# State-space scan chain with its running value in a PSUM bank, and the taps' kernels in a bank of the turned taps

## The chip, the cores and the metric

The kernel runs on one core of a Trainium2 chip. The metric is the device time of one execution in microseconds (us). Engines are named as in the profile: PE (matrix multiply; PEld is its weight load), DVE (vector), ACT (scalar), POOL (GpSimd) and SP (which here issues DMAs; its queue is SPq). SBUF is the working memory. PSUM is the memory of eight banks that PE writes into; a bank holds 512 fp32 numbers in each of 128 partitions. In the program `bank[0]` to `bank[7]` are these eight banks.

## The reference

The reference is a stack of six blocks on a sequence of 512 tokens of width 1024. The change touches one of them, the state-space ("s5") mixer, cut here to what matters:

```python
def _s5_mixer(h, w_in, log_dt, lambda_re, lambda_im, b_re, b_im, c_re, c_im, d_skip, w_glu, w_out):
    u, z = jnp.split(h @ w_in, 2, axis=-1)                 # 1024 + 1024 columns
    ...
    # 64 groups of 16 channels, 64 complex states each: x[t] = a * x[t-1] + (bb @ u[t])
    bu_re = jnp.einsum('gpc,bkgc->bkgp', bb_re, u_c)
    bu_im = jnp.einsum('gpc,bkgc->bkgp', bb_im, u_c)
    ar, ai, sr, si = lax.associative_scan(_complex_affine_combine, (a_re, a_im, bu_re, bu_im), axis=1)
    ...
    y = jnp.einsum('gcp,bkgp->bkgc', cr32, xr) - jnp.einsum('gcp,bkgp->bkgc', ci32, xi)
    ...
    y = jax.nn.gelu(y + d_skip * u)
    ga, gb = jnp.split(y @ w_glu, 2, axis=-1)
    return (ga * jax.nn.sigmoid(gb) * jax.nn.silu(z)) @ w_out
```

## The kernel before

**The large products.** Each weight tile of 128 x 1024 comes by DMA into one of four buffers `raw` (issued on SPq, L127 and L135), is rounded into `whi` by a DVE cast (`split_tile`, L171), and its remainder `wlo` is made on POOL (L163, in the s5 stage L2474). PE then runs 24 matmuls of 128x512 for the tile: `whi` and `wlo` against the high and low parts of the activations. `whi` and `wlo` have two buffers each, so the cast of a tile waits until PE is done with the tile two places back (`tile_done`).

**The s5 stage.** Eight tiles of w_in give `u`. SP rearranges each of them with 16 small DMAs (`sp_blocks`, L145), which put it into `sz` in blocks of every fourth token; between these SP issues the `raw` loads of the next weight tiles (L127). The eight tiles of `z` are multiplied inside the loop below, a quarter of a tile (6 matmuls) at a time (`product_beside`, L595 to L597).

The loop has 16 steps g; two steps (an even g and the odd one after it) belong to one of eight channel tiles f = g // 2. For each step five pieces of work run on PE, written out by hand in `pe_s5`:

- **inputs** (L2511, 8 matmuls): `bu` of step g+1 into `bank[2]` or `bank[3]`.
- **lags** (L2521, only odd g, 8 matmul records of 128x512 or less): the four shortest taps straight from `su`, into `bank[6]`. They need `xk`, which ACT copies from the kernels' bank (L2645).
- **states** (L2534, 32 small matmuls): the output of step g-1 from its states `sx`, into `bank[6]`. They wait for DVE (`s_xim`).
- **turned taps** (L2484, even g, 8 transposes) of tile f+1 into `bank[4]` and `bank[5]`, copied out by ACT (`act_turned_taps`, L2626) into `bt`; or **kernels** (L2495 and L2497, odd g) of tile f+1 into `bank[7]`, copied out by ACT (`act_kernels`, L2645).
- two quarters of a `z` tile, 12 matmuls.

In the order of step g on PE: lags (odd g), states of step g-1, inputs of step g+1, turned taps (even g) or kernels (odd g), 12 product matmuls.

DVE computes **the chain** of a step (`s5_chain`, L2379 to L2397, nine instructions in a row): turn the inputs by a table (`e_r`, `e_i`), scan with `tensor_tensor_scan`, turn back, and write the states `sx`. `a` and `b` are the SBUF tiles `sp_` and `sb_`. After an odd chain DVE casts the next weight tile (L171); after an even chain it makes the low part `yl` of the output of the tile before (`s5_lo`, L2367). POOL makes the tables `se` of each step (six instructions, L2464 to L2471), then, for even g, `wlo` of a `z` tile (L2474). `act_decay` (L2634) makes the scan's factors `dk`.

Of the kernel before, what the change touches and what calls it, by code (L numbers as in the profile page):

```python
# [9 lines left out]
ALU = mybir.AluOpType  # L10
# [37 lines left out]
def build(nc, A, out, names=tuple(s[0] for s in STAGES)):  # L48
# [5 lines left out]
    with ExitStack() as ctx:  # L54
# [3 lines left out]
        def sem(name):  # L58
            return ctx.enter_context(nc.semaphore(name))

        psum = ctx.enter_context(nc.psum_tensor("bank", [P, 8, S], F32))
        bank = [psum[:, b, :] for b in range(8)]
# [110 lines left out]
        def product(pe, par, to, rhs_hi, rhs_lo, chunks, first, last, before=None):  # L173

            for k in range(chunks):
                if before is not None:
                    before(k)
                w_h, w_l = whi[:, par, k * P:(k + 1) * P], wlo[:, par, k * P:(k + 1) * P]
                pe_h, pe_l = rhs_hi(k), rhs_lo(k)
                nc.tensor.matmul(to, w_h, pe_h, start=first and k == 0, stop=False)  # L180
                nc.tensor.matmul(to, w_h, pe_l, start=False, stop=False)  # L181
                last_mm = nc.tensor.matmul(to, w_l, pe_h, start=False, stop=last and k == chunks - 1)  # L182
            return last_mm
# [347 lines left out]
        e_r = sem("e_r")  # L531
# [1557 lines left out]
        dk = (ssq, lnv)  # L2089
# [23 lines left out]
        s_bt = sem("s_bt")  # L2113
        s_k = sem("s_k")
        s_kd = sem("s_kd")
# [4 lines left out]
        s_r = sem("s_r")  # L2120
        s_v = sem("s_v")
        s_q = sem("s_q")
# [236 lines left out]

        STEPS5 = 2 * KC  # L2360
        GLU = (0, 1, 2, 3)
        TURN, KERN = (4, 5), 7

        def s5_lo(dve, f):

# [3 lines left out]
        def s5_chain(dve, g):  # L2369

            a, b = sp_[:], sb_[:]
            e_r, e_i = (se[:, g % 2, c:c + 1, :].broadcast_to([P, 2, 2 * KB]) for c in range(2))
            bu = bank[2 + g % 2].rearrange("p (c t) -> p c t", c=2)
            in_pairs = lambda x: x.rearrange("p c (o t) -> p c o t", o=2)
            dve.wait_ge(s_bu, g + 1)
            dve.wait_ge(s_e, 6 * g + 6)
            if g:
                dve.wait_ge(s_xim, g)
            nc.vector.tensor_tensor(a, bu, e_r, ALU.mult)  # L2379
            nc.vector.tensor_tensor(b, bu, e_i, ALU.mult).then_inc(s_free, 1)  # L2380
            dve.wait_ge(s_free, g + 1)
            nc.vector.tensor_tensor(a[:, 0, :], a[:, 0, :], b[:, 1, :], ALU.add).then_inc(s_r, 1)
            nc.vector.tensor_tensor(a[:, 1, :], a[:, 1, :], b[:, 0, :], ALU.subtract).then_inc(s_r, 1)
            dve.wait_ge(s_r, 2 * g + 2)
            dve.wait_ge(s_dk, 2 * g + 2)
            nc.vector.tensor_tensor_scan(b.rearrange("p c t -> p (c t)"), dk[g % 2][:], a.rearrange("p c t -> p (c t)"), 0.0,  # L2386
                                         ALU.mult, ALU.add).then_inc(s_v, 1)
            dve.wait_ge(s_v, g + 1)
            nc.vector.tensor_tensor(a, b, e_r, ALU.mult).then_inc(s_q, 1)  # L2389
            dve.wait_ge(s_q, 2 * g + 1)  # L2390
            nc.vector.tensor_tensor(b, b, e_i, ALU.mult).then_inc(s_q, 1)  # L2391
            dve.wait_ge(s_q, 2 * g + 2)
            if g >= 2:
                dve.wait_ge(s_y, g - 1)
            pairs = [in_pairs(x) for x in (a, b)]
            nc.vector.tensor_tensor(sx[:, g % 2, 0, :, 1:], pairs[0][:, 0], pairs[1][:, 1], ALU.subtract)
            nc.vector.tensor_tensor(sx[:, g % 2, 1, :, 1:], pairs[0][:, 1], pairs[1][:, 0], ALU.add).then_inc(s_xim, 1)  # L2397

# [78 lines left out]
        def pe_taps_turn(pe, f):  # L2477

            pe.wait_ge(s_xb, 2 * f + 2)
            if f:  # L2480
                pe.wait_ge(s_bt, 2 * f)
            for c in range(2):
                for q in range(4):
                    mm = nc.tensor.transpose(bank[TURN[c]][:, q * P:(q + 1) * P], xb[:, c, q].rearrange("p r h -> p (r h)"), ident)  # L2484
                mm.then_inc(s_tr, 1)

        def pe_kernels(pe, f):

            pe.wait_ge(s_xc, 3 * f + 3)
            if f:  # L2490
                pe.wait_ge(s_kd, 4 * f)
            for q in range(4):
                rows = slice(32 * q, 32 * q + 32)
                for c in range(2):
                    nc.tensor.matmul(bank[KERN][rows, 0:LB * 32], xb[:, c, q, LB - 1, :], xc[:, f % 2, 0:LB, c, rows],  # L2495
                                     start=c == 0, stop=False)
                mm = nc.tensor.matmul(bank[KERN][rows, 0:32], ident[:, rows], xd[:, rows], start=False, stop=True)  # L2497
            mm.then_inc(s_k, 1)
# [39 lines left out]
        def pe_s5(pe):  # L2538
            t0, o0 = T0["s5_in"], O0["s5_in"]

            def input_tile(j):
                pe.wait_ge(w_lo, t0 + j + 1)
                pe.wait_ge(acc_free[j % 2], (o0 + j) // 2 + 1)
                product(pe, j % 2, acc[j % 2][:], lambda k: xh[:, k, :], lambda k: xl[:, k, :],
                        KC, True, True).then_inc(tile_done, 1)

            products_from_norm(pe, "s5_in", ORDER[N_S5])
            for j in range(4, 7):
                input_tile(j)
            pe_taps_turn(pe, 0)  # L2550
            pe_kernels(pe, 0)
            input_tile(7)
            pe_inputs(pe, 0)
            for g in range(STEPS5):
                f = g // 2
                if g % 2:
                    pe_lags(pe, f)
                if g:
                    pe_states(pe, g - 1)
                if g + 1 < STEPS5:  # L2560
                    pe_inputs(pe, g + 1)
                if f + 1 < KC:
                    if g % 2 == 0:
                        pe_taps_turn(pe, f + 1)
                    else:
                        pe_kernels(pe, f + 1)
                for part in range(2):
                    product_beside(pe, "s5_in", 8, 0, 4, 4 * f + 2 * (g % 2) + part)
            t0, o0 = T0["s5_glu"], O0["s5_glu"]

            def glu(t, chunks):
                for k in chunks:
                    if t < 2:
                        pe.wait_ge(s_gl, k + 1)
                    w_h, w_l = whi[:, t % 2, k * P:(k + 1) * P], wlo[:, t % 2, k * P:(k + 1) * P]
                    nc.tensor.matmul(bank[GLU[t % 4]][:], w_h, yh[:, k, :], start=k == 0, stop=False)  # L2576
                    nc.tensor.matmul(bank[GLU[t % 4]][:], w_h, yl[:, k, :], start=False, stop=False)  # L2577
                    mm = nc.tensor.matmul(bank[GLU[t % 4]][:], w_l, yh[:, k, :], start=False, stop=k == KC - 1)  # L2578
                return mm

            for t in range(2):
                pe.wait_ge(w_lo, t0 + t + 1)
                pe.wait_ge(acc_free[t], (o0 + t) // 2 + 1)
                glu(t, range(KC - 1))
                if t == 0:
                    pe_states(pe, STEPS5 - 1)
            for t in range(2):
                glu(t, (KC - 1,)).then_inc(tile_done, 1)
            for t in range(2, 16):
                pe.wait_ge(w_lo, t0 + t + 1)  # L2590
                if t < 4:
                    pe.wait_ge(s_free, STEPS5)
                pe.wait_ge(acc_free[t % 2], (o0 + t) // 2)
                glu(t, range(KC)).then_inc(tile_done, 1)
            pe_residual(pe, "s5_out", ORDER[N_FINAL], lambda k: pe.wait_ge(s_ol, k + 1), rhs=[(lambda k: gh[:, k, :], lambda k: gl[:, k, :])])
# [24 lines left out]
        def act_turned_taps(act, f):  # L2620

            for c in range(2):
                act.wait_ge(s_tr, 2 * f + c + 1)
                if f:
                    act.wait_ge(s_bu, 2 * f)
                nc.scalar.activation(bt[:, 4 * c:4 * c + 4, :].rearrange("p j s -> p (j s)"), bank[TURN[c]][:],  # L2626
                                     ACT.Copy).then_inc(s_bt, 1)
# [33 lines left out]
        def act_s5(act):  # L2661
            t0, o0 = T0["s5_in"], O0["s5_in"]
            for j in range(KC):
# [5 lines left out]
                if j == 5:  # L2669
# [1 line left out]
                    act_taps_in(act, 0)  # L2671
                    act_taps_out(act, 0)
                    act_decay(act, 0)
            act_turned_taps(act, 0)
            act_kernels(act, 0)
            act_taps_in(act, 1)
            act_decay(act, 1)
# [71 lines left out]
        def _(act):  # L2749
# [4 lines left out]
            for key, name in blocks:  # L2754
# [17 lines left out]
                if name == "s5":  # L2772
                    act_s5(act)
                    out_stage = "s5_out"
# [225 lines left out]
```

## Time and profile before

| | us |
|---|---|
| time of one execution, median of 3 runs | 2107.71 (2105.72 to 2107.86) |
| the profiled execution: its own time | 2108.85 |
| the profiled execution: its span, first to last instruction | 2107.1 |
| PE busy | 1991.7 (95% of the span) |
| DVE busy | 1148.8 (55%) |
| POOL busy | 810.9 (38%) |
| ACT busy | 607.4 (29%) |

The span is divided into stages with different limits, so shares over the whole span say little of one stage. The loop of the s5 stage, which the change touches, lies between about 523 and 666 us, some 7% of the span. What bounds it is read from that stretch alone: who waits, and for whom, and how long a pair of steps takes.

### The profile page before, as it was taken

To read this page: it belongs to the slowest core of one execution; us is meant where nothing else is said; L and a number is where in the kernel's file an instruction comes from. 1 tells how busy PE (TensorE), PEld (TensorE's weight loads), DVE (VectorE), ACT (ScalarE), POOL (GpSimd) and SP (SyncE) were. 2 spreads that over 40 slices of the span, in tenths; PEclk is the share of its full clock that TensorE was granted. 3 is DMA by queue.
4 is the path that set the end of the run, shared out by engine and by line. 5 is a ranking of instruction groups with operands and counts; after the bars stand their busy time and mean duration, and the time that the engine had idled before them with its cause. 6 is when DMAs were issued, how large, how long until landed. Compare 5 with 4: busy or idle time off the path is not lost.

```text
span 2107.1 us, 26825 instructions
## 1 busy us (share of the span) xinstructions
PE 1991.7 (95%) x9916; PEld 1562.5 (74%) x9916; DVE 1148.8 (55%) x2072; ACT 607.4 (29%) x1164; POOL 810.9 (38%) x420
## 2 busy tenths in 40 slices
PE   7999999787998996999999999999899999999999
PEld 4877777566777874666668888888578778888887
DVE  6748998576996434555465444522443355445411
ACT  3125566222553113454432111100332222111100
POOL 2441221244774443222224444444233334444444
PEclk9789999999999998999999999999999999999999
DMA  4520010111201222111112222233222222222231
GB/s 163 157 91 31 31 41 31 61 69 54 79 31 51 92 98 77 59 61 60 60 51 92 100 98 91 100 105 105 72 70 70 79 71 92 100 92 97 100 128 72
DMA packets 55300, 167.64 MB, mean 80 GB/s; under 512 B 8080, under 2 KB 16144, under 8 KB 54816
## 3 DMA queue, kind: packets, MB, share of 16 engines
q1 hardware_dynamic: 47904, 155.22, 21.3%
q10 hardware_dynamic: 7296, 11.08, 1.8%
q8 instruction: 65, 1.06, 0.2%
q14 instruction: 35, 0.29, 0.0%
HBM read 157.88 MB, written 2.10 MB: 76 GB/s over the span
## 4 chain that ended last, share of the span: by engine, by line
issue 40%; PE 32%; POOL 15%; DVE 10%; SPq 2%; ACT 0%; POOLq 0%; DMA 0%; DVEq 0%; ACTq 0%
POOL wlo L163 14%; PE bank L180 7%; PE bank L182 7%; PE bank L181 6%; SPq L145 2%; DVE prob L1628 2%; DVE ssb L1615 1%; PE bank L2576 1%; PE bank L2578 1%; PE bank L2577 1%; DVE sb__134 L2391 1%; DVE sb__134 L2386 1%; PE bank L1260 1%; PE bank L1285 1%; DVE sp__133 L2389 1%
## 5 line engine op out<-in xcount | busy, mean ns | idle before, releaser
L163 POOL TENSOR_TENSOR wlo<-raw,whi 128x1024 fp32r<-128x1024 f32 x252 | 606.5, 2407 | 990.4 <-DVE whi L171 990.4
L171 DVE CAST whi<-raw 128x1024 fp32r<-128x1024 f32 x288 | 203.4, 706 | 430.0 <-PE bank L182 235.3
L180 PE MATMUL bank<-xh,whi 128*128 128x512 f32 x704 | 277.0, 393 | 9.3 <-POOL wlo L163 9.3
L181 PE MATMUL bank<-xl,whi 128*128 128x512 f32 x704 | 275.9, 392 | 0.0
L182 PE MATMUL bank<-xh,wlo 128*128 128x512 f32 x704 | 275.6, 391 | 0.0
L595 PE MATMUL bank<-xh,whi 128*128 128x512 f32 x424 | 177.3, 418 | 1.5 <-POOL wlo L163 1.5
L597 PE MATMUL bank<-xh,wlo 128*128 128x512 f32 x424 | 165.9, 391 | 0.0
L596 PE MATMUL bank<-xl,whi 128*128 128x512 f32 x424 | 165.3, 390 | 0.0
L180 PEld LDWEIGHTS bank<-xh,whi 128*128 128x128 f32 x704 | 133.5, 190 | 38.3 <-POOL wlo L163 10.6
L181 PEld LDWEIGHTS bank<-xl,whi 128*128 128x128 f32 x704 | 133.6, 190 | 27.8
L182 PEld LDWEIGHTS bank<-xh,wlo 128*128 128x128 f32 x704 | 133.4, 190 | 28.0
L180 PE MATMUL bank<-ghi,whi 128*128 128x512 f32 x352 | 136.9, 389 | 0.0
L181 PE MATMUL bank<-glo,whi 128*128 128x512 f32 x352 | 136.9, 389 | 0.0
L182 PE MATMUL bank<-ghi,wlo 128*128 128x512 f32 x352 | 136.9, 389 | 0.0
L1676 POOL TENSOR_TENSOR wlo<-raw,whi 128x1024 fp32r<-128x1024 f32 x20 | 47.2, 2359 | 154.8 <-DVE whi L171 154.8
L595 PEld LDWEIGHTS bank<-xh,whi 128*128 128x128 f32 x424 | 79.7, 188 | 27.9 <-issue 13.4
L597 PEld LDWEIGHTS bank<-xh,wlo 128*128 128x128 f32 x424 | 79.6, 188 | 17.8
L596 PEld LDWEIGHTS bank<-xl,whi 128*128 128x128 f32 x424 | 79.9, 188 | 16.3 <-issue 2.2
L1628 DVE TENSOR_SCALAR prob<-prob,gsig,stat 128x128 f32<-128x128 f32 (+3 forms) x128 | 87.2, 723 | 2.3
L477 DVE TENSOR_TENSOR upad<-bank,rstd 128x512 f32<-128x512 f32 x44 | 30.5, 692 | 102.4 <-PE bank L182 87.4
L224 ACT ACTIVATE bank<-h 128x512 f32<-128x512 f32 x42 | 25.2, 602 | 209.7 <-DVE h L401 200.9
L490 DVE TENSOR_TENSOR bank<-bank,rstd 128x512 f32<-128x512 f32 x44 | 30.8, 700 | 99.5 <-PE bank L182 94.2
(384 smaller groups left out, 4030.9 us busy)
## 6 DMA issues: line engine op xcount, KB each, us to landing
raw<-in_weights_dram SPq DMA_DIRECT2D x288, 512.0 KB, 3.2
h<-in_x_dram SPq DMA_DIRECT2D x2, 1024.0 KB, 7.5
sz<-su SPq DMA_DIRECT2D x128, 16.0 KB, 1.8
out_dram<-h ACTq DMA_DIRECT2D x4, 512.0 KB, 2.6
etab<-in_even_tables_dram ACTq DMA_DIRECT2D x1, 1730.0 KB, 6.4
x_kh<-kvc_h ACTq DMA_DIRECT2D x2, 256.0 KB, 3.6
x_kl<-kvc_l ACTq DMA_DIRECT2D x2, 256.0 KB, 7.1
x_vh<-kvc_h ACTq DMA_DIRECT2D x2, 256.0 KB, 7.1
```

The costliest lines, as they stand in the source:

```text
L145: sp.dma_start(sz[32 * r:32 * r + 32, j, q * P:(q + 1) * P], su[32 * q:32 * q + 32, j, r * P:(r + 1) * P]).then_inc(s_ub[j % 4], 16)
L163: nc.gpsimd.tensor_tensor(wlo[:, s % 2, :], raw[:, s, :], whi[:, s % 2, :].bitcast(F32), ALU.subtract).then_inc(w_lo, 1)
L171: nc.vector.tensor_copy(whi[:, t_of_4 % 2, :], raw[:, t_of_4, :]).then_inc(w_hi, 1)
L180: nc.tensor.matmul(to, w_h, pe_h, start=first and k == 0, stop=False)
L181: nc.tensor.matmul(to, w_h, pe_l, start=False, stop=False)
L182: last_mm = nc.tensor.matmul(to, w_l, pe_h, start=False, stop=last and k == chunks - 1)
L490: nc.vector.tensor_tensor(gv, acc[1][:], rstd[:], ALU.mult).then_inc(acc_free[1], 1)
L595: nc.tensor.matmul(to[:], w_h, xh[:, k, :], start=k == 0, stop=False)
L596: nc.tensor.matmul(to[:], w_h, xl[:, k, :], start=False, stop=False)
L597: mm = nc.tensor.matmul(to[:], w_l, xh[:, k, :], start=False, stop=k == KC - 1)
L1628: mul = nc.vector.tensor_scalar(prob[:, br, hd, 0:w], prob[:, br, hd, 0:w], gsig[:, qb, g:g + 1], stat[:, 8 + 2 * br + hd:9 + 2 * br + hd] ...
L1676: nc.gpsimd.tensor_tensor(wlo[:, r % 2, :], raw[:, r % 4, :], whi[:, r % 2, :].bitcast(F32), ALU.subtract).then_inc(w_lo, 1)
```

## The change

The chain's running value moves from the SBUF tile `sp_` to `bank[7]` (called `x`). The first product, the two sums, the scan, the second turning product and one operand of the last two instructions now work on that bank; the scan and the second product work in place. `sp_` keeps the first turning product, `sb_` holds only one product of the first turn. To free `bank[7]`, the taps' kernels go into `bank[4]`, which the turned taps use too: the turned taps now also wait until ACT has copied the kernels out (`s_kd`), and the kernels wait until ACT has copied the first half of the turned taps out (`s_bt`). Ahead of the loop PE multiplies the last `u` tile before the first kernels instead of after them, and ACT copies the first turned taps out one tile earlier.

```diff
-        TURN, KERN = (4, 5), 7
+        TURN, KERN, CHAIN = (4, 5), 4, 7
...
             a, b = sp_[:], sb_[:]
+            x = bank[CHAIN].rearrange("p (c t) -> p c t", c=2)
...
-            nc.vector.tensor_tensor(a, bu, e_r, ALU.mult)
+            nc.vector.tensor_tensor(x, bu, e_r, ALU.mult)
             nc.vector.tensor_tensor(b, bu, e_i, ALU.mult).then_inc(s_free, 1)
             dve.wait_ge(s_free, g + 1)
-            nc.vector.tensor_tensor(a[:, 0, :], a[:, 0, :], b[:, 1, :], ALU.add).then_inc(s_r, 1)
-            nc.vector.tensor_tensor(a[:, 1, :], a[:, 1, :], b[:, 0, :], ALU.subtract).then_inc(s_r, 1)
+            nc.vector.tensor_tensor(x[:, 0, :], x[:, 0, :], b[:, 1, :], ALU.add).then_inc(s_r, 1)
+            nc.vector.tensor_tensor(x[:, 1, :], x[:, 1, :], b[:, 0, :], ALU.subtract).then_inc(s_r, 1)
             dve.wait_ge(s_r, 2 * g + 2)
             dve.wait_ge(s_dk, 2 * g + 2)
-            nc.vector.tensor_tensor_scan(b.rearrange("p c t -> p (c t)"), dk[g % 2][:], a.rearrange("p c t -> p (c t)"), 0.0,
-                                         ALU.mult, ALU.add).then_inc(s_v, 1)
+            nc.vector.tensor_tensor_scan(bank[CHAIN], dk[g % 2][:], bank[CHAIN], 0.0, ALU.mult, ALU.add).then_inc(s_v, 1)
             dve.wait_ge(s_v, g + 1)
-            nc.vector.tensor_tensor(a, b, e_r, ALU.mult).then_inc(s_q, 1)
+            nc.vector.tensor_tensor(a, x, e_r, ALU.mult).then_inc(s_q, 1)
             dve.wait_ge(s_q, 2 * g + 1)
-            nc.vector.tensor_tensor(b, b, e_i, ALU.mult).then_inc(s_q, 1)
+            nc.vector.tensor_tensor(x, x, e_i, ALU.mult).then_inc(s_q, 1)
...
-            pairs = [in_pairs(x) for x in (a, b)]
+            pairs = [in_pairs(v) for v in (a, x)]
...
         def pe_taps_turn(pe, f):
             pe.wait_ge(s_xb, 2 * f + 2)
             if f:
                 pe.wait_ge(s_bt, 2 * f)
+                pe.wait_ge(s_kd, 4 * f)
...
         def pe_kernels(pe, f):
             pe.wait_ge(s_xc, 3 * f + 3)
-            if f:
-                pe.wait_ge(s_kd, 4 * f)
+            pe.wait_ge(s_bt, 2 * f + 1)
...
             pe_taps_turn(pe, 0)
+            input_tile(7)
             pe_kernels(pe, 0)
-            input_tile(7)
             pe_inputs(pe, 0)
...
                     act_decay(act, 0)
-            act_turned_taps(act, 0)
+                if j == 6:
+                    act_turned_taps(act, 0)
             act_kernels(act, 0)
```

Inside the loop no engine's order changes. Ahead of it two do. On ACT, just before the loop (`su` is the copy of a `u` tile out of its bank, `bt` the turned taps, `sq` the kernels' copy `xk`, `xb` the taps of tile 1):

```order
 L2665 ACTIVATE su<-bank 128x128x4
 L2668 ACTIVATE seedt<-tables 128x1
+L2626 ACTIVATE bt<-bank 128x512 x2
 L2665 ACTIVATE su<-bank 128x128x4
 L2668 ACTIVATE seedt<-tables 128x1
-L2626 ACTIVATE bt<-bank 128x512 x2
 L2645 ACTIVATE sq<-bank 32x4x32 x4
 L2604 ACTIVATE xb<-taps 64x4x8x16 x2
```

The copy of the turned taps now stands before the copy of the last `u` tile and no longer behind it.

On PE, at the same place (L2485 is the line of the turned taps in the changed kernel, L180 to L182 a product tile of 24 matmuls whose first three rows stand here, L2495 and L2497 the kernels, L2511 the inputs of steps 0 and 1):

```order
+L2485 MATMUL bank<-tables,xb 128x128 x8
+L180 MATMUL bank<-xh,whi 128x512
+L181 MATMUL bank<-xl,whi 128x512
+L182 MATMUL bank<-xh,wlo 128x512
...
 L2495 MATMUL bank<-xc,xb 32x128 x2
 L2497 MATMUL bank<-xd,tables 32x32
...
 L2511 MATMUL bank<-sz,bt 128x128 x8
```

The last `u` tile now runs between the turned taps and the kernels; before, it ran between the kernels and the inputs.

## Rows read from the trace of the kernel before

**Rows 1.** Waits of PE, 500 to 670 us: total us, times, longest.

```profile
PE bank L2534 <- DVE sx L2397: 9.2, 8, 1.6
...
PE bank L2511 <- ACT bt L2626: 2.3, 1, 2.3
```

**Rows 2.** Busy us (x instructions) in 17 us of the loop.

```profile
core 0: us, PE busy (x) PEld busy (x) DVE busy (x) ACT busy (x) POOL busy (x), PEclk, DMA share, GB/s
...
580.00:597.00 17.00, 15.91 (x145) 13.12 (x144) 16.66 (x21) 8.93 (x19) 13.29 (x14) 1.00 0.09 32
```

**Rows 3.** Timeline of one pair, DVE: start us, duration us, line.

```profile
565.59 0.68 DVE L2379 TENSOR_TENSOR sp__133<-bank,se 128x512 f32<-128x512 f32 x1
...
571.12 2.79 DVE L2391 TENSOR_TENSOR sb__134<-sb__134,se 128x512 f32<-128x512 f32 x1
...
574.62 0.68 DVE L171 CAST whi<-raw 128x1024 fp32r<-128x1024 f32 x1
575.22 0.68 DVE L2379 TENSOR_TENSOR sp__133<-bank,se 128x512 f32<-128x512 f32 x1
...
582.78 0.68 DVE L2379 TENSOR_TENSOR sp__133<-bank,se 128x512 f32<-128x512 f32 x1
```

**Rows 4.** The chain's lines, all 16 steps: duration ns min/median/max, first and last start.

```profile
L2379 DVE TENSOR_TENSOR sp__133<-bank,se x16: 681/683/692, 525.4 to 653.5; 128x512 f32<-128x512 f32 x16
...
L2386 DVE TENSOR_TENSOR_SCAN sb__134<-ssq,sp__133 x8: 1225/1635/1644, 527.5 to 646.7; 128x512 f32<-128x512 f32 x8
...
L2391 DVE TENSOR_TENSOR sb__134<-sb__134,se x16: 691/1706/2790, 529.5 to 657.6; 128x512 f32<-128x512 f32 x16
```

**Rows 5.** Timeline of the same pair, PE, POOL and ACT.

```profile
563.83 0.39 PE L597 MATMUL bank<-xh,wlo 128*128 128x512 f32 x1
564.06 2.32 PE L2521 MATMUL bank<-su,sq 128*128 128x512 f32 x8
566.30 1.94 PE L2534 MATMUL bank<-sx,xc 128*32 128x128 f32 x32
...
573.27 0.39 PE L597 MATMUL bank<-xh,wlo 128*128 128x512 f32 x1
574.76 1.94 PE L2534 MATMUL bank<-sx,xc 128*32 128x128 f32 x32 [1.10 <-DVE sx L2397]
...
577.62 1.04 PE L2484 MATMUL bank<-tables,xb 128*128 128x128 f32 x8
...
581.26 1.02 PE L2521 MATMUL bank<-su,sq 128*128 128x512 f32 x2
...
570.50 2.86 POOL L2474 TENSOR_TENSOR wlo<-raw,whi 128x1024 fp32r<-128x1024 f32 x1
...
570.73 1.14 ACT L2645 ACTIVATE sq<-bank 32x128 f32<-32x128 f32 x4 [5.46 <-PE bank L2497]
...
578.26 1.09 ACT L2626 ACTIVATE bt<-bank 128x512 f32<-128x512 f32 x2 [0.38 <-PE bank L2484]
```

**Rows 6.** Timeline of the first step: SPq, DVE, PE.

```profile
510.89 10.31 SPq L145 DMA_DIRECT2D sz<-su  x16
521.25 0.58 SPq L127 DMA_DIRECT2D raw<-in_weights_dram  x1
...
524.82 0.69 DVE L171 CAST whi<-raw 128x1024 fp32r<-128x1024 f32 x1 [9.89 <-DMA raw<-in_weights_dram]
525.42 0.68 DVE L2379 TENSOR_TENSOR sp__133<-bank,se 128x512 f32<-128x512 f32 x1
...
531.14 0.69 DVE L2379 TENSOR_TENSOR sp__133<-bank,se 128x512 f32<-128x512 f32 x1
...
529.64 2.32 PE L2521 MATMUL bank<-su,sq 128*128 128x512 f32 x8
531.89 1.94 PE L2534 MATMUL bank<-sx,xc 128*32 128x128 f32 x32
```

**Rows 7.** A group by line elsewhere: count, busy us, mean ns, idle before.

```profile
L490 DVE TENSOR_TENSOR bank<-bank,rstd 128x512 f32<-128x512 f32 x44 | 30.8, 700 | 99.5 <-PE bank L182 94.2 <-PE bank L340 5.3
```

## Prediction, made before the changed kernel ran

> **What bounds the kernel now.** I read the waits of PE first, because the rest of the kernel follows PE. In the stretch of the s5 loop PE waits 9.2 us in eight places for the last instruction of DVE's chain, and once 2.3 us, ahead of the loop, for ACT's copy of the turned taps [rows 1]. Next comes the timeline of one pair of steps, an odd one and the even one after it. On DVE the first instruction of a chain starts at 565.59, the next at 575.22, the one after that at 582.78 [rows 3]. A pair takes 582.78 - 565.59 = 17.19 us, and DVE has next to no idle time in it: in 17.00 us of the loop it is busy 16.66 us, PE 15.91 [rows 2]. On PE the same pair has one gap: the last product matmul starts at 573.27, the states only at 574.76, with 1.10 us marked as a wait for DVE [rows 5]. So DVE is the bound of the loop and PE a close second.
>
> How much faster could PE go? A product matmul is followed 0.23 us later by the lags where nothing is waited for (563.83 to 564.06). The half from the lags to the last product matmul takes 573.27 + 0.23 - 564.06 = 9.44 us, the other half, from the states to the next lags, 581.26 - 574.76 = 6.50 us [rows 5]. PE alone needs 15.94 us for a pair, 1.25 us less than now.
>
> Why is DVE slow? The chain's lines have very uneven durations. The instruction that takes one operand from PSUM lasts 681 to 692 ns in all 16 steps. The same shape with both operands in SBUF (L2391) lasts 691 ns at best, 1706 at the median and 2790 at most, and the scan 1225 or 1635 [rows 4]. The long L2391 starts at 571.12 and runs 2.79 us, ending within 0.6 us of the 2.86 us POOL instruction that began at 570.50 [rows 3, 5]. The first chain, in which POOL stood still, takes 531.14 - 525.42 = 5.72 us from its start to the next chain's [rows 6]. Cast and yl take 0.60 us each (575.22 - 574.62 for the cast [rows 3]; the yl subtraction follows at the same spacing), so the average chain in the loop takes (17.19 - 1.2) / 2 = 8.0 us. DVE instructions with two SBUF inputs and POOL's instructions hold each other up, and that costs 2.3 us a chain.
>
> **The change, part by part.** *The chain in PSUM.* No instruction is added. After the change each of the nine has at most one full SBUF operand, the other being in a bank, as L2379 had already. I therefore expect every one at its undisturbed duration. The price of PSUM as place of output: L490, from a bank to a bank, takes 700 ns [rows 7] against the 691 of SBUF, 9 ns more, for some eight instructions 0.07 us. That gives a chain S of 5.8 us. For the scan in place in a bank no row exists. The nearest are 1225 ns, in SBUF undisturbed, and 1635 ns, in SBUF in most steps [rows 4]; I take 1225, as the longer time went with POOL's work. S is bounded by 5.7 and today's 8.0.
>
> The Trainium skill (Perfetto Trace Analysis, section Optimizing Scalar/DVE Operations) speaks against the change: it gives a DVE instruction an access overhead of about 60 ns in SBUF and 125 ns in PSUM. With seven instructions newly reading a bank that would be an estimated 0.45 us more a chain, S = 6.2 us and a total gain 0.4 us smaller, through the first chain alone. The rows disagree, since 683 ns with a bank is no longer than 691 without.
>
> *What S must stay under.* First, DVE's sum: 2 S + 1.2 must not exceed PE's 15.94, so S up to 7.4. Second, the even chain starts only after the cast, and the cast waits for the end of the odd half's last product matmul (573.27 + 0.39). PE wants that chain's states after the 6.50 us half and the lags of 2.24 us (566.30 - 564.06) [rows 5]. From 8.74 us go 0.16 for the matmul's end and 0.7 for cast and semaphore, which leaves 7.8. With S at 5.8 both hold with over 1.5 us to spare, DVE gets some 3 us idle a pair, and the loop is PE's.
>
> *The gain in the loop.* Seven of the eight waits lie behind product matmuls and return 1.25 us each, 8.75; the last, ahead of the last states in the loop, returns its 1.6 [rows 1]. That makes 10.35; by the marked waits alone it is 9.2. Matmul ends are modelled, so the spacing is the better scale, but an instruction with a fresh wait may not keep the tightest spacing: I take 9.9.
>
> *Ahead of the loop.* Running the last u tile before the kernels lets ACT copy the turned taps beneath it, and the 2.3 us wait goes [rows 1]. Most of that is caught at once. The first chain starts behind a cast at 524.82 that waited for a weight tile. That tile's DMA was issued at 521.25, right when SP had finished issuing the 16 small DMAs begun at 510.89 (510.89 + 10.31 = 521.20) [rows 6]. SP's queue is neither shortened nor reordered, so the first chain still ends at about 531.0. PE's first states start at 531.89 behind the lags; they can come forward to 531.1, 0.8 us. What is late next is chain 0 itself: PE should wait there about 1.2 us. The taps of tile 1 still come from ACT behind the kernels; a short wait of PE for them falls inside those 1.2 us.
>
> *The new waits in the loop.* The kernels wait for ACT's first copy of the turned taps: it is done by 579.35 and the kernels come after lags that begin at 581.26. The turned taps wait for the kernels' copy: done by 571.87, turned at 577.62 [rows 5]. Both cost nothing while those margins, about 2 and 6 us, last; with the loop 1.25 us shorter the second falls to 4.5. Behind a late turned-taps step would stand the products and then everything on PE. POOL and ACT only gain room: POOL's instructions lose what DVE's SBUF pairs took from them. The cast and yl still share with POOL and cost what they cost.
>
> Sum: 9.9 + 0.8 = 10.7 us. After the loop every stage starts from PE's products and moves along. The profiled execution took 2108.85 us for a span of 2107.1, so it would take 2098.15; the median of the runs lies 1.14 below that execution: **2097.0 us**, 0.5% faster.
>
> **The rivals.** *Half of it.* The chain gets faster but still ends last in one half, because the scan in a bank takes 1.6 us longer or more, or the semaphores between dependent instructions come later from PSUM. At S = 7.9 the second condition is missed by 0.1 and DVE's pair is 17.0: gain 1 to 6 us, time 2102 to 2107. For it: no row shows a scan on a bank or nine dependent instructions there. Against it: a 1.6 us margin.
>
> *The change doesn't do what it says.* If DVE and POOL met over something else than the second SBUF operand, S stays at 8.0 and DVE's 17.19 stays; the earlier start is lost behind DVE: 2107.7. Against it: L2379, undisturbed in all 16 steps [rows 4].
>
> *Slower.* The scan in place, reading and writing one bank while it carries a value from element to element, runs several times slower. It decides from 1.2 + (8.0 - 5.8) = 3.4 us upward. At four times its time, 4.9 us, S is 9.5, a pair 2 x 9.5 + 1.2 = 20.2, 3.0 us more than now, for eight pairs 24: 2132. Against it: L490 works bank to bank at 700 ns [rows 7], and it runs beside PE as here.
>
> **How the numbers follow.** About 0.2% (4.2 us) is what a measurement of this kernel can tell from no change. Forecast 0.75; half 0.11, of which 0.05 with a gain over 4.2 us; no effect 0.08; slower 0.06. Faster is 0.75 + 0.05 = 0.80, the same 0.06 + 0.08 = 0.14, slower 0.06. The forecast's own range, with gains from 8.5 to 12.5, is 2095.2 to 2099.2; taking in the better part of the second case gives **2094.5 to 2103.5**.
>
> **What would show it.** Right: the counterpart of L2391 and the scan at one duration in all steps (about 0.70 and 1.23 us); the PE wait for L2397 down to one of about 1.2 us at step 0; DVE idle about 3 us a pair, waiting for PE's products; 15.9 us between pairs; the 2.3 us wait gone. Wrong: waits for L2397 left in the loop with short chain instructions (a latency I did not see), a scan well over 1.3 us, or new PE waits for ACT at the turned taps or kernels.

## The result, and the profile after

| | before | after |
|---|---|---|
| time of one execution, median, us | 2106.72 (2105.35 to 2107.86, 4 runs) | 2094.61 (2091.97 to 2095.07, 4 runs) |
| the profiled execution: its own time, its span, us | 2108.85, 2107.1 | 2094.43, 2092.6 |

After over before is 0.994, with an interval of 0.9923 to 0.9957. By the medians the change gains 12.1 us where 10.7 were forecast. The interval, taken as a gain, runs from 9.1 to 16.2 us and holds the forecast too, so the times alone do not tell the two apart; the stretches of the profiles, below, do.

First the waits of PE after the change, 490 to 670 us (total us, times, longest us), which answer to [rows 1]:

```profile
PE bank L180 <- POOL wlo L163: 8.5, 2, 5.3
PE bank L2576 <- POOL wlo L163: 3.0, 1, 3.0
PE bank L2534 <- DVE sx L2397: 1.3, 1, 1.3
PE bank L2485 <- ACT xb L2604: 0.6, 1, 0.6
```

Of eight waits for the chain's last instruction one is left, and the wait for the copy of the turned taps is gone. The waits for POOL's `wlo` lie outside the loop, in weight stages whose code the change doesn't touch; L2576 belongs to the GLU, the product with `w_glu` behind the loop. DVE now waits instead (same view, DVE):

```profile
DVE whi L171 <- PE bank L597: 21.9, 7, 3.6
```

Those are seven casts that wait for the end of PE's products, about 3 us each. The sides have changed, as the busy times of 17.00 us of the loop show (start and end, length, then busy us and instructions of PE, PEld, DVE, ACT and POOL, the granted clock, DMA share and GB/s), which answers to [rows 2]:

```profile
560.00:577.00 17.00, 17.00 (x148) 13.69 (x147) 13.53 (x24) 10.09 (x21) 11.54 (x15) 1.00 0.39 133
```

PE has no gap left; DVE has 3.5 us of idle time. The chain's lines, as in [rows 4] (duration in ns at minimum, median and maximum, first and last start):

```profile
L2380 DVE TENSOR_TENSOR bank<-bank,se x16: 684/692/700, 524.4 to 640.7; 128x512 f32<-128x512 f32 x16
...
L2387 DVE TENSOR_TENSOR_SCAN bank<-ssq,bank x8: 1228/1229/1229, 526.5 to 636.7; 128x512 f32<-128x512 f32 x8
...
L2389 DVE TENSOR_TENSOR sp__133<-bank,se x16: 691/692/694, 527.8 to 644.1; 128x512 f32<-128x512 f32 x16
...
L2391 DVE TENSOR_TENSOR bank<-bank,se x16: 699/699/700, 528.5 to 644.8; 128x512 f32<-128x512 f32 x16
```

The spread is gone. L2391, whose longest was 2790 ns, takes 699 or 700 ns each time; the scan, 1635 in most steps before, 1229 (eight steps are shown, the other eight take 1229 as well). The median of 1706 ns that L2391 had before was the duration of no instruction. It is the middle between two groups: in eight steps it took 691 to 693 ns, and no POOL instruction ran beside it; in the other eight it took 2719 to 2790 ns, beside 2.2 us of POOL's `wlo`. One of the short ones, and the POOL instruction that had ended at 580.19, before it began (before):

```profile
578.53 1.66 POOL L2471 TENSOR_TENSOR se<-se,setmp 128x256 f32<-128x256 f32 x1
580.78 0.69 DVE L2391 TENSOR_TENSOR sb__134<-sb__134,se 128x512 f32<-128x512 f32 x1
```

It is not ACT that stretches them: ACT works beside all the short ones, and not at all beside the long one at 649.50. After the change a chain inside the loop looks like this:

```profile
570.24 0.69 DVE L2380 TENSOR_TENSOR bank<-bank,se 128x512 f32<-128x512 f32 x1
570.84 0.68 DVE L2381 TENSOR_TENSOR sb__134<-bank,se 128x512 f32<-128x512 f32 x1
...
575.74 0.68 DVE L2367 TENSOR_TENSOR yl<-xf,yh 128x512 fp32r<-128x512 f32 x1
576.34 0.69 DVE L2380 TENSOR_TENSOR bank<-bank,se 128x512 f32<-128x512 f32 x1
```

From its first product to yl it takes 575.74 - 570.24 = 5.50 us, and yl 0.60 more. On PE the same pair as in [rows 5], from lags to lags:

```profile
559.86 2.32 PE L2521 MATMUL bank<-su,sq 128*128 128x512 f32 x8
...
569.07 0.39 PE L597 MATMUL bank<-xh,wlo 128*128 128x512 f32 x1
569.39 1.95 PE L2534 MATMUL bank<-sx,xc 128*32 128x128 f32 x32
...
575.89 1.34 PE L2521 MATMUL bank<-su,sq 128*128 128x512 f32 x3
```

The states follow the last product matmul after 0.32 us instead of 1.49, and the pair takes 575.89 - 559.86 = 16.03 us instead of 17.20.

Where did the time go over the whole span? I divided both profiles at five instructions of PE: the first turned taps, the first states, the first matmul of the GLU (L2576), the last one of that line, and the first matmul of L693 in the stage behind.

| stretch, us | before | after | shorter by |
|---|---|---|---|
| start to first turned taps | 513.2 | 512.4 | 0.8 |
| to first states | 18.7 | 17.7 | 1.0 |
| the loop, to first GLU matmul | 125.9 | 116.1 | 9.8 |
| GLU, first to last matmul | 96.4 | 95.1 | 1.3 |
| to L693 | 103.9 | 102.3 | 1.6 |
| to the end | 1249.0 | 1249.1 | -0.1 |

The first row lies ahead of anything that the change touches, and over all profiles below it varies from 509.7 to 513.2. The 2.9 us of GLU and the stretch behind it were forecast at zero; the second half of the experiments is about them.

### The profile page after: what moved, and what is told of

The parts are those of the page before. It is cut to its first block, busy times and chain, and to the rows that moved or that the text cites. A ratio compares the mean times of both kernels' runs of the same rounds, so it can differ in the third digit from the quotient of the medians.

```text
span 2092.6 us, 26826 instructions
## 1 busy us (share of the span) xinstructions
PE 1987.7 (95%) x9916; PEld 1560.9 (75%) x9916; DVE 1115.0 (53%) x2072; ACT 607.5 (29%) x1164; POOL 788.0 (38%) x420
## 4 chain that ended last, share of the span: by engine, by line
issue 40%; PE 36%; POOL 15%; DVE 6%; SPq 2%; ACT 0%; POOLq 0%; DMA 0%; DVEq 0%; ACTq 0%
POOL wlo L163 14%; PE bank L180 7%; PE bank L182 7%; PE bank L181 7%; SPq L145 2%; DVE prob L1628 2%; DVE ssb L1615 1%; PE bank L2576 1%; PE bank L2578 1%; PE bank L2577 1%; PE bank L1260 1%; PE bank L2534 1%; PE bank L1285 1%; PE bank L595 1%; PE bank L1184 1%
## 5 line engine op out<-in xcount | busy, mean ns | idle before, releaser
L180 PE MATMUL bank<-xh,whi 128*128 128x512 f32 x704 | 276.9, 393 | 9.3 <-POOL wlo L163 9.3
L182 PE MATMUL bank<-xh,wlo 128*128 128x512 f32 x704 | 275.6, 391 | 0.0
L180 PEld LDWEIGHTS bank<-xh,whi 128*128 128x128 f32 x704 | 133.5, 190 | 38.3 <-POOL wlo L163 10.6
L182 PEld LDWEIGHTS bank<-xh,wlo 128*128 128x128 f32 x704 | 133.3, 189 | 28.0
L180 PE MATMUL bank<-ghi,whi 128*128 128x512 f32 x352 | 136.9, 389 | 0.0
L182 PE MATMUL bank<-ghi,wlo 128*128 128x512 f32 x352 | 136.9, 389 | 0.0
L596 PEld LDWEIGHTS bank<-xl,whi 128*128 128x128 f32 x424 | 79.9, 188 | 16.2 <-issue 2.2
```

Source lines behind the costliest of these rows:

```text
L596: nc.tensor.matmul(to[:], w_h, xl[:, k, :], start=False, stop=False)
```

## The experiments

The expectations go by theories. A is the prediction's mechanism, with what lies behind the loop left to chance; B says that the later part belongs to the change and comes back in every run. C and D came up later: by C it matters at which point in time a wait of PE falls, by D how densely PE worked in the loop before it.

**The change once more**, unchanged.

> The changed kernel once more. Theory A (the loop and the start gave what the sum says, 10.7 us; the rest of the first measured gain of 12.1 us comes from the stretches behind two long waits of PE after the loop, where the granted clock was half and came back earlier in the first profile of the changed kernel, by chance): from the loop's first states to the first GLU matmul 116.0 us again, within 0.2; the half-clock stretches behind those two waits differ from the first profile, or between the runs by 1 us and more; gain over the kernel before between 9 and 13 us. Theory B (the change itself moves what comes after the loop, and gives 1.3 and 1.6 us there each time): half-clock stretches as in the first profile, gain 12 to 14 us in all rounds.

2093.0 us (6 runs) against 2107.23 (23 runs on the same chip), ratio 0.9949 [0.9932, 0.9966]. The loop took 116.1 us, GLU 95.2, the stretch to L693 102.7. Behind the loop that is 2.4 us less than in the first profile of the kernel before, so most of the 2.9 us came back; as far as they were called chance, that was wrong. The time is less clear: by the medians the gain is 14.2 us, by the ratio 10.7; one of the six runs took 2101.84 us. The short wait of PE for the first chain is shorter here than in the first profile (0.6 instead of 1.3 us).

**The chain back in SBUF**, all else of the change kept: the banks, the new waits, the order at the start.

```diff
-            nc.vector.tensor_tensor(x, bu, e_r, ALU.mult)
+            nc.vector.tensor_tensor(a, bu, e_r, ALU.mult)
...
-            nc.vector.tensor_tensor_scan(bank[CHAIN], dk[g % 2][:], bank[CHAIN], 0.0, ALU.mult, ALU.add).then_inc(s_v, 1)
+            nc.vector.tensor_tensor_scan(b.rearrange("p c t -> p (c t)"), dk[g % 2][:], a.rearrange("p c t -> p (c t)"), 0.0,
+                                         ALU.mult, ALU.add).then_inc(s_v, 1)
```

> All of the change but the place of the chain: kernels in the bank of the turned taps, new waits, new order ahead of the loop, and the chain in its two SBUF tiles as before. Theory A: the pair of steps is 17.2 us again and DVE has no idle time; the start's 0.8 us is lost behind DVE; the time is that of the kernel before, within 1.5 us. Rival (the new order ahead of the loop or the shared bank gives a part of the gain by itself): 2 to 4 us faster than before.

2107.03 us (11 runs), ratio 1.0001 [0.9992, 1.001]. PE's waits for the chain are back:

```profile
PE bank L2534 <- DVE sx L2397: 11.3, 9, 2.0
```

The loop takes 126.8 us. The place of the running value carries the whole gain; moving the kernels' bank, with the new order at the start, is worth nothing that could be told and costs nothing.

**Only the new order at the start**, put into the kernel before.

```diff
             pe_taps_turn(pe, 0)
-            pe_kernels(pe, 0)
             input_tile(7)
+            pe_kernels(pe, 0)
...
-            act_turned_taps(act, 0)
+                if j == 6:
+                    act_turned_taps(act, 0)
```

> The kernel before with the new order ahead of the loop alone: the last u tile before the first kernels, the first turned taps copied out one tile earlier; banks and chain as before. Theory A: PE's 2.3 us wait for the turned taps is gone, and about as much is lost again behind the chain; time as before within 1.5 us. Rival: 2 us faster.

2106.95 us (12 runs), ratio 1.0002 [0.9992, 1.0013]. The 2.3 us wait for ACT's copy is gone, 1.5 us are caught ahead of the first states (17.2 instead of 18.7), and the loop gives 1.3 back (127.2 instead of 125.9): DVE's chains bound it, and a PE that starts earlier only waits longer.

```profile
PE bank L2534 <- DVE sx L2397: 9.8, 8, 2.0
```

**Half the chain in the bank**: the first turn and its two sums in SBUF, the scan from SBUF into the bank, the second turn there.

```diff
-            nc.vector.tensor_tensor(x, bu, e_r, ALU.mult)
+            nc.vector.tensor_tensor(a, bu, e_r, ALU.mult)
...
-            nc.vector.tensor_tensor(x[:, 0, :], x[:, 0, :], b[:, 1, :], ALU.add).then_inc(s_r, 1)
+            nc.vector.tensor_tensor(a[:, 0, :], a[:, 0, :], b[:, 1, :], ALU.add).then_inc(s_r, 1)
...
-            nc.vector.tensor_tensor_scan(bank[CHAIN], dk[g % 2][:], bank[CHAIN], 0.0, ALU.mult, ALU.add).then_inc(s_v, 1)
+            nc.vector.tensor_tensor_scan(bank[CHAIN], dk[g % 2][:], a.rearrange("p c t -> p (c t)"), 0.0,
+                                         ALU.mult, ALU.add).then_inc(s_v, 1)
```

> The change, but only the second half of the chain in the bank: the first turn and the two sums stay in SBUF, the scan reads SBUF and writes the bank, the second turn works on the bank. Theory A (two SBUF inputs are what POOL holds up; the loop is PE's as long as a chain stays under 7.4 us): sums and scan at 0.68 to 0.84 and 1.63 us in most steps, the other lines at 0.70; chain about 6.6 us; pair of steps 15.9 us, and the whole within 1 us of the full change. Rival (what counts is DVE's time, and the gain is shared out by instruction): half of the gain, 5 to 7 us faster than before.

2096.01 us (6 runs), ratio 0.9952 [0.9938, 0.9966]. One profile holds both kinds of instruction, so it shows the price of a second SBUF operand line by line:

```profile
L2384 DVE TENSOR_TENSOR sp__133<-sp__133,sb__134 x16: 411/836/2625, 524.7 to 643.9; 128x256 f32<-128x256 f32 x16
...
L2387 DVE TENSOR_TENSOR_SCAN bank<-lnv,sp__133 x8: 1231/1640/1644, 531.7 to 644.3; 128x512 f32<-128x512 f32 x8
```

With two SBUF inputs the sum takes 411 to 2625 ns and the scan 1231 or 1640, though it now writes a bank; the second turn, which reads the bank, keeps to about 700. It is the inputs that matter for the scan. In 12 of the 16 steps the chain takes 6.4 to 6.8 us, under the 7.4 of the prediction's first limit; one, near the end, takes 8.2. PE's pairs are 16.03 us as in the full change, and the loop, at 117.8 us, is 1.7 longer, with two waits of PE for the chain, 2.9 us together.

**Two more, and four more, instructions in the chain** of the full change. They repeat its first product into `a`, each behind the one before, and their values aren't used.

```diff
             nc.vector.tensor_tensor(x, bu, e_r, ALU.mult)
+            for n in range(2):
+                if g or n:
+                    dve.wait_ge(s_q, 4 * g + n)
+                nc.vector.tensor_tensor(a, bu, e_r, ALU.mult).then_inc(s_q, 1)
+            dve.wait_ge(s_q, 4 * g + 2)
```

> The change with two more instructions in each chain: the product of the bank of inputs and a table into SBUF, done twice more, each waiting for the one ahead (0.72 us each by the change's own spacing of dependent instructions). Chain 5.7 + 1.4 = 7.2 us, DVE's sum for a pair 15.6. Theory A (the loop is PE's up to a chain of 7.4 us): pair of steps still 15.9 to 16.2 us; the first chain is 1.4 us later and PE with it; 1.4 to 4 us slower than the change, so still 8 us faster than before. Rival (DVE still sets the pace of the loop): 16 chains x 1.44 = 23 us slower than the change.

> The same with four more instructions: chain 8.6 us, DVE's sum for a pair 18.4, over PE's 15.9. Theory A: DVE is the bound again, pair of steps 18.4 us, 7 x 2.5 + 2.9 = 20 us slower than the change, slower than before by about 8 us; PE waits again for the chain's last instruction. Rival (PE's pace has slack elsewhere): under 10 us slower than the change.

With two, 2097.74 us (5 runs), ratio 0.996 [0.9947, 0.9973], the loop 118.1 us; with four, 2111.47 (12 runs), ratio 1.0031 [1.0018, 1.0044], the loop 131.2 us. On DVE, two more (first product of an even chain, of the next odd one, and the cast that follows it):

```profile
570.80 0.69 DVE L2380 TENSOR_TENSOR bank<-bank,se 128x512 f32<-128x512 f32 x1
...
578.35 0.69 DVE L2380 TENSOR_TENSOR bank<-bank,se 128x512 f32<-128x512 f32 x1
...
586.14 1.14 DVE L171 CAST whi<-raw 128x1024 fp32r<-128x1024 f32 x1 [0.75 <-PE bank L597]
```

and four more:

```profile
568.27 0.69 DVE L2380 TENSOR_TENSOR bank<-bank,se 128x512 f32<-128x512 f32 x1
...
586.30 0.69 DVE L2380 TENSOR_TENSOR bank<-bank,se 128x512 f32<-128x512 f32 x1
```

Chain and yl take 578.35 - 570.80 = 7.55 us with two more, 1.45 longer than the 576.34 - 570.24 = 6.10 of the change; without the 0.60 of yl, S is 6.95. DVE still has 0.75 us to wait for PE at the cast, and PE's pairs stay at 16.03 us. With four more the pair is 586.30 - 568.27 = 18.03 us, DVE's own sum, from which S is (18.03 - 1.2) / 2 = 8.4, and PE waits 15.8 us in 14 places. That is a little less than the 18.4 expected, because the expectation started from a chain of 5.7 us instead of 5.5. The point at which DVE becomes the bound lies between 6.95 and 8.4 us; the prediction's 7.4 lies there too.

**The first cast behind the first chain**, to take away the last wait for a chain.

```diff
+                if g == 0:
+                    dve.wait_ge(tile_done, t0 + KC)
+                    split_tile(dve, (KC + 1) % 4, (t0 + KC + 1) // 4)
```

(The same two lines go from the last round of the loop ahead of it.)

> The change, and DVE casts the second z tile behind the first chain instead of ahead of it. Theory A (the first states wait 1.3 us for a chain that waited for a weight tile's DMA it does not need): the first chain starts about 3 us earlier, the first states come straight behind the lags, and the whole is 1.2 us faster than the change. Rival (another wait takes its place at once, ACT's factors or POOL's tables): no difference.

2092.65 us (6 runs), ratio 0.994 [0.9928, 0.9952]. The wait is gone and the first states come 16.4 us after the turned taps instead of 17.0 to 17.7. The interval overlaps that of the change itself, 0.9932 to 0.9966, so the cast's place is worth nothing that could be told.

**The kernel before once more**, as a control of the stretches.

> The kernel before once more, for its stretches behind PE's two long waits after the loop. Theory A (their length is chance): they differ from the first profile of it by 0.5 us or more in at least one of the two, and the times of the rounds scatter by 2 us or more. Theory B (the change shortens them): as in the first profile, 5.7 us of half clock behind the first wait.

2106.22 us (10 runs), ratio 0.9997 [0.9986, 1.0007]; GLU 96.5, the stretch to L693 104.1.

What lies behind the 2.9 us? In GLU, PE waits in both kernels in the same place for the same tile, after the same matmul. Before:

```profile
670.78 0.40 PE L2578 MATMUL bank<-yh,wlo 128*128 128x512 f32 x1
674.16 0.79 PE L2576 MATMUL bank<-yh,whi 128*128 128x512 f32 x1 [2.98 <-POOL wlo L163]
674.75 0.63 PE L2577 MATMUL bank<-yl,whi 128*128 128x512 f32 x1
...
679.44 0.63 PE L2576 MATMUL bank<-yh,whi 128*128 128x512 f32 x1
679.87 0.44 PE L2577 MATMUL bank<-yl,whi 128*128 128x512 f32 x1
```

After:

```profile
659.09 0.40 PE L2578 MATMUL bank<-yh,wlo 128*128 128x512 f32 x1
662.47 0.79 PE L2576 MATMUL bank<-yh,whi 128*128 128x512 f32 x1 [2.98 <-POOL wlo L163]
663.06 0.63 PE L2577 MATMUL bank<-yl,whi 128*128 128x512 f32 x1
...
665.19 0.51 PE L2576 MATMUL bank<-yh,whi 128*128 128x512 f32 x1
665.55 0.39 PE L2577 MATMUL bank<-yl,whi 128*128 128x512 f32 x1
```

The gap is 3.38 us in both. Behind it 13 matmuls before, and 6 after, take 0.63 us or close to it instead of 0.39. The windows of that stretch show why, by the granted clock (the last but two of the numbers), before and then after:

```profile
674.10:680.00 5.90, 5.84 (x14) 4.59 (x15) 3.55 (x3) 0.63 (x1) 2.34 (x2) 0.50 0.50 181
```

```profile
662.40:665.30 2.90, 2.83 (x7) 2.25 (x8) 2.86 (x2) 0.00 (x0) 2.34 (x2) 0.50 0.53 181
```

TensorE runs at 1.2 instead of 2.4 GHz for 5.7 us before and for 2.7 after. A slow matmul follows the one before by 0.43 us instead of 0.23; seven fewer of them save 1.4 us, the 1.3 of the table. In the stretch behind there is a second place, L244, after a wait for DVE of the same 2.07 us in both. Before, then after:

```profile
802.74 1.96 PE L244 MATMUL bank<-ssq,tables 128*128 128x512 f32 x2 [2.07 <-DVE ssq L237]
804.49 1.90 PE L246 MATMUL bank<-sq,tables 128*128 128x512 f32 x2
```

```profile
789.77 1.10 PE L244 MATMUL bank<-ssq,tables 128*128 128x512 f32 x2 [2.07 <-DVE ssq L237]
790.71 1.02 PE L246 MATMUL bank<-sq,tables 128*128 128x512 f32 x2
```

The mean granted clock of the 4 us around is 0.60 before and 1.00 after, and the four matmuls are 1.7 us shorter: the 1.6 of the table. Is it the faster loop ahead that keeps the clock up (D), or only the place in time at which the same wait falls (C)? The next two kernels shift it, with transposes ahead of GLU into a bank that is free there; their results aren't used. They are work of PE as well, so they shift the wait and fill PE at once.

**The change, with ten transposes ahead of GLU, and the kernel before, with sixteen.**

```diff
+            pe.wait_ge(s_bt, 2 * KC)
+            for n in range(10):
+                nc.tensor.transpose(bank[5][:, n % 4 * P:(n % 4 + 1) * P], xb[:, 0, n % 4].rearrange("p r h -> p (r h)"), ident)
```

> The change with ten more transposes on PE (their result is not used) between the loop and the GLU: the loop and the GLU are untouched, the GLU only starts some 1.2 us later. In the profiles so far the half-clock stretch behind PE's 3.4 us wait in the GLU lasts 2.7 to 4.4 us in the five kernels whose loop is PE's and 5.7 to 6.2 us in the five whose loop is DVE's. Theory C (it goes by where the wait falls in time, counted from the clock's last return ahead of the loop; the change only moved it): a shift of 1.2 us makes it about 5 us, and the GLU 0.5 to 1.2 us longer, with a loop that is PE's as before. Theory D (it goes by how densely PE worked in the loop): 2.7 to 4.4 us as in the five.

> The kernel before with sixteen more transposes at the same place, some 1.9 us. Theory C: the half-clock stretch shrinks from 5.7 to about 3.8 us although the loop is DVE's, and the GLU gets about 0.8 us shorter. Theory D: 5.7 us or more.

The change: 2094.7 us (4 runs), ratio 0.9958 [0.9941, 0.9975]. The kernel before: 2106.96 (10 runs), 1.001 [1.0001, 1.002]. The transposes make the loop's stretch 1.0 and 1.3 us longer. In the shifted change the same wait stands, and no matmul behind it is slow; the clock in the 4 us behind the wait is full:

```profile
661.72 0.50 PE L2576 MATMUL bank<-yh,whi 128*128 128x512 f32 x1 [2.98 <-POOL wlo L163]
662.06 0.40 PE L2577 MATMUL bank<-yl,whi 128*128 128x512 f32 x1
```

```profile
662.00:666.00 4.00, 4.00 (x18) 3.21 (x18) 3.24 (x3) 0.63 (x1) 2.03 (x1) 1.00 0.58 193
```

By C I had expected the slow stretch there to grow to 5 us, by D to stay at 2.7 to 4.4; it vanished, and GLU took 93.8 us. In the shifted kernel before, with its slow loop, the slow stretch fell from 5.7 to about 3.6 us, as C had it (3.8) and D had not, GLU took 95.4, and L244 ran at full clock:

```profile
801.07 1.10 PE L244 MATMUL bank<-ssq,tables 128*128 128x512 f32 x2 [2.07 <-DVE ssq L237]
```

So 1.0 to 1.3 us of unrelated work takes slow matmuls away, in either kernel. D falls. C holds only in so far as a shift changes the stretch: for the changed kernel it had the direction wrong, so no rule for where a wait comes out well is shown. Each shifted kernel has one profile, and the padding uses up what the clock gives back, so the times show nothing of a gain.

**GLU in another order**, on top of the kernel with the later cast: the last block (three matmuls) of the first GLU tile now comes behind four blocks of the second tile instead of seven. The first tile is finished earlier, so DVE can cast the third tile earlier; it is the third for whose `wlo` PE waits.

```diff
-                glu(t, range(KC - 1))
+                glu(t, range(KC - 1) if t == 0 else range(4))
...
-            for t in range(2):
-                glu(t, (KC - 1,)).then_inc(tile_done, 1)
+            glu(0, (KC - 1,)).then_inc(tile_done, 1)
+            glu(1, range(4, KC)).then_inc(tile_done, 1)
```

> The version with the cast behind the first chain, and the first GLU tile finished in the middle of the second one instead of together with it (its last three matmuls moved ahead of the second tile's last twelve). DVE can cast the third tile 2.8 us earlier. Expected: PE's wait of 3.0 us for that tile falls to 1 us or less, the granted clock stays at its full level there or returns within 3 us, and the whole is 3 to 5 us faster than the version with the later cast, about 2089 us. Rival (the wait moves to the third and fourth tile's casts or their DMAs): under 1 us faster.

2092.94 us (5 runs), ratio 0.9946 [0.9933, 0.996]. PE's wait in GLU shrinks from 3.0 to 0.5 us:

```profile
PE bank L2580 <- POOL wlo L163: 0.5, 1, 0.5
```

The clock doesn't fall there, and GLU takes 91.3 us, 4.0 less than with the later cast alone. But the stretch behind takes 103.8 us instead of 102.4, since now L244 runs at half clock. The span, 2087.8 us, is the shortest of all; the 3 to 5 us expected do not show in the times, as the interval of the ratio overlaps those of the change and of the later cast. No version tried beats the change by what can be measured.

The second place followed the same line throughout. L244 and L246 ran slow in the kernel before, in its repeat, and in the kernels with the chain in SBUF, the start order alone, half the chain, four more instructions and the other GLU order; their stretch to L693 was 103.8 to 104.6 us. They ran at full clock in the change, its repeat, and with two more, the later cast and both shifts: 102.0 to 102.7. That list contains both a slow loop at full clock and fast loops at half clock, which again speaks against D.

## Why the prediction was right in its mechanism and short by 1.4 us

- *Why the chain was slow.* Right. Two inputs in SBUF were the cause: with the chain back in SBUF nothing is left of the gain, and the half chain shows short and long instructions side by side, divided by their inputs. That POOL is the other side is read from the traces: the long instructions are those beside which POOL worked, and POOL's own became shorter with the change. No run takes POOL's work away.
- *The chain's length S.* Right in kind, 0.3 too long: 5.50 us inside the loop, 5.8 forecast. The forecast started from the first chain, which takes 530.13 - 524.41 = 5.72 us after the change, as it did before, because the next one does not follow at once (DVE is idle for 0.13 us); so POOL had cost 2.5 us a chain, not 2.3. The scan in place takes 1229 ns (1225 taken), a product from bank to bank up to 700. The rival that the scan would be several times slower falls with that.
- *The rule that speaks against the change.* The Trainium skill (Perfetto Trace Analysis, section Optimizing Scalar/DVE Operations) would have made S an estimated 6.2 us. This trace does not agree: a product from a bank to a bank is followed by the next after 0.60 us (570.24 to 570.84), as yl, all in SBUF, is (575.74 to 576.34).
- *The limits on S.* Right, as far as tried: at 6.95 PE's pairs hold their 16.03 us, at 8.4, two instructions further, they don't.
- *The gain in the loop.* 9.9 us taken, 9.8 measured (9.4 between the two repeats). A pair is 1.17 us shorter instead of 1.25, since the states, which now wait for nothing there, follow the product after 0.32 us and not after 0.23; the last states return 1.7 instead of 1.6. The prediction had allowed for a looser spacing, but its 9.9 was a choice between 9.2 and 10.35, and that it fits to 0.1 is luck.
- *Ahead of the loop.* 0.8 forecast, 1.0 measured (1.7 between the two repeats), and the wait of 1.2 us for chain 0 stands there with 1.27. The wait for the taps of tile 1 was foreseen as short; it is 0.6.
- *New waits.* Right: neither `s_kd` nor `s_bt` shows as a wait of PE.
- *After the loop.* This step failed: "After the loop every stage starts from PE's products and moves along", a term of 0. Measured were 1.3 us in GLU and 1.6 in the stretch behind (1.3 and 1.4 between the two repeats). The waits there do move along, at their old lengths, but what TensorE does behind them doesn't: the clock falls or stays up with the place in time where the wait falls. A loop that ends some 11 us earlier moved two such waits, and both came out better.

How sure is that last step? That it is the clock, and that it isn't the loop's density, the runs show. Why the change moves the waits to a better place and not to a worse one can't be read from anything known before it ran; for the prediction, that both came out better was luck. The Trainium skill (TensorE: Matmul & The Clock Gate, section What's actually happening) says that the window in which the clock gate watches the engine runs free and isn't restarted by a kernel's start. The trace agrees with it in one respect, that equal waits had unequal consequences. That the same kernels came out alike in run after run is not explained by it. The profiles show one thing more: in all 13 the granted clock last returns to full, ahead of the loop, 3.8 to 4.1 us before the first turned taps, though these lie anywhere from 509.7 to 513.2 us. Up to there the clock's changes keep their place against the program; what holds them there stays open.

The 2.9 us don't stand one to one in the medians. The two profiled spans differ by 14.5 us, of which 0.8 lie ahead of the change, and the profiled execution of before was 2.1 us over the median of before (2108.85 against 2106.72), that of after 0.2 under its own. The medians differ by 12.1, 1.4 more than forecast: 2094.61 us lies outside the forecast's own range (2095.2 to 2099.2) and just inside the wider one, the repeat's 2093.0 outside both. The 1.4 us alone could be chance; the stretches behind the loop, alike in two profiles of each kernel, tell that there is more and where it came from. From the first turned taps to the end of the span the change takes 13.6 us less in the first pair of profiles and 14.3 in the repeats.

## What to carry to other kernels

Where DVE and POOL work at the same time, look at the spread of each DVE line: where instructions of one shape differ widely in duration they may be meeting POOL. Look at the single durations and at what POOL does beside them, since a median can lie between two groups. Here, moving one of the two SBUF inputs into a free PSUM bank gave the shortest time at every step, and the kernel gained because DVE was the bound. Move only as much as brings the chain under the next bound: half the move was worth all but 1.7 us of the loop here, and beyond that DVE only idles. And give a sum of terms a margin for waits of PE that move: here 2.9 us came from stages that the change does not touch.

## What was not expected of the hardware

A wait of PE has no fixed price. The same 3.38 us gap, after the same matmul, was followed by 5.7 us at 1.2 GHz (the kernel before), by 2.7 us (the change) and by none at all (the change shifted by 1.0 us); the same 2.07 us wait ahead of L244 by 3.6 us of slow matmuls or by 2.0 us of fast ones. It also showed that a faster POOL comes with a faster DVE: its `wlo` instructions in the loop (L2474), at a mean of 2851 ns before, took 2360 after, and the last table instruction (L2471) 790 instead of 1650, in the stretch from 530 to 640 us:

```profile
L2474 POOL TENSOR_TENSOR wlo<-raw,whi 128x1024 fp32r<-128x1024 f32 x7 | 16.5, 2360 | 0.0
L2471 POOL TENSOR_TENSOR se<-se,setmp 128x256 f32<-128x256 f32 x14 | 11.1, 790 | 0.0
```

Both engines had paid for each other's operands: with the chain back in SBUF these lines take 2851 and 1648 ns again. The Trainium skill (SBUF — State Buffer, section Who interferes with whom) says that a DVE instruction with two SBUF inputs contends with a GpSimd instruction that reads SBUF, and that one with at most one, outside the modes that use two ports, doesn't. This trace agrees, with 2790 ns at most for L2391 before and 700 after.
